# Sharing the squares between two engines, reordering the first loads, and moving GpSimd's subtractions and products in a decoder layer on eight cores

## What was changed

- Squares: ScalarE squares the even tiles of x, VectorE the odd ones (by a product of the tile with itself), and adds the pairs. The last tile's two halves are shared between both engines, and its sum is taken by halves. TensorE does small products of ones in between (`keep_warm`).
- Loads: the eight tiles of x go first, with c behind the first, then the first key weights, and then the columns of constants. Of each pair of modulation rows the scale's comes before the shift's.
- Constant products for the second sub-layer move behind the key projection's loop; the exponential of the first half of the inverse root no longer waits for the logarithm of the second; the table for both is loaded earlier.
- GpSimd: the third and fourth low parts of the value weights wait for the gates. The exponents take one subtraction of 1024 columns for a head and one minimum with zero, where they were 8 instructions of both operations on 128 columns each. The products of decay and keys (`decayed_keys`) move from ahead of the inversion to its end: two heads before the inverse's rows are copied, two after.
- TensorE: the fourth head's key products come two tiles of the value projection earlier.

Left out are the hunks that declare two semaphores.

```diff
--- before.py
+++ after.py
...
@@ -48,7 +48,7 @@
 SH1, SC1, GT1, SH2, SC2, GT2 = (m * KT for m in range(NMOD))
 
 
-ADA_FIRST = [t for k in range(KT) for t in (SH1 + k, SC1 + k)]
+ADA_FIRST = [t for k in range(KT) for t in (SC1 + k, SH1 + k)]
 ADA_ORDER = ADA_FIRST + [m + k for m in (GT1, SC2, SH2, GT2) for k in range(KT)]
 ADA_DVE = 16
 ADA_GT2 = 40
@@ -476,13 +478,13 @@
                     sp.wait_ge(s.ring_used, i - RING - KT + 1)
                 sp.dma_start(ring[i % RING][:, :], wbig[i]).then_inc(s.ring_in[i % RING], 16)
 
-            sp.dma_start(x_t[:, 0, :], x[0]).then_inc(s.x_in[0], 16)
+            for k in range(KT):
+                sp.dma_start(x_t[:, k, :], x[k]).then_inc(s.x_in[k], 16)
+                if k == 0:
+                    sp.dma_start(c_row[0:1, :], c).then_inc(s.c_in, 16)
+            load_wk(0)
             sp.dma_start(col[:, :], cols).then_inc(s.cols_in, 16)
-            sp.dma_start(c_row[0:1, :], c).then_inc(s.c_in, 16)
-            for k in range(1, KT):
-                sp.dma_start(x_t[:, k, :], x[k]).then_inc(s.x_in[k], 16)
             sp.dma_start(ba_raw[:, :, :], wba).then_inc(s.ba_in, 16)
-            load_wk(0)
             for i in range(ADA_SLOTS):
                 load_ada(i)
             load_wk(1)
@@ -573,33 +575,40 @@
                                ba_split[:, :, 0:2 * NH].bitcast(F32), ALU.subtract).then_inc(s.ba_lo, 1)
             for j in range(NH):
                 pool.wait_ge(s.wv_hi, j + 1)
+                if j == 2:
+                    pool.wait_ge(s.gate_dve, 10)
                 pool.tensor_tensor(wv_lo[:, j, :, :], wv_raw[:, j, :, :], wv_hi[:, j, :, :].bitcast(F32),
                                    ALU.subtract).then_inc(s.wv_lo, 1)
 
 
-            def exponents(dst, hd, n, part):
-                at = hd * TT + n
-                return pool.tensor_scalar(dst, dec[:, hd, n, part], gate_sums[:, at:at + 1], 0.0, ALU.subtract, ALU.min)
+            def exponents(dst, src, sums, count):
+
+                pool.tensor_tensor(dst, src, sums.to_broadcast([P, count, P]), ALU.subtract).then_inc(s.decay_diff, 1)
 
             pool.wait_ge(s.grid, 2)
             pool.wait_ge(s.k_mm, NH)
+            sums_by_head = gate_sums[:, :].rearrange("p (h t) -> p h t", t=TT)
             for i in range(NH):
+                hd = KO[i]
                 pool.wait_ge(s.gate_bc_in[i], s.gate_bc_base[i] + 16)
-                for n in range(TT):
-                    ins = exponents(lt[:, KO[i], n, :], KO[i], n, slice(0, P))
-                ins.then_inc(s.decay_step, 1)
-            for hd in range(NH):
-                exponents(att_dec[:, hd, 0:2], hd, TT - 2, slice(P - 2, P))
-                ins = exponents(att_dec[:, hd, 2:OUT], hd, TT - 1, slice(0, P))
-            ins.then_inc(s.decay_step, 1)
+                exponents(lt[:, hd, :, :], dec[:, hd, :, :], sums_by_head[:, hd, :].unsqueeze(2), TT)
+                pool.wait_ge(s.decay_diff, i + 1)
+                pool.tensor_scalar(flat(lt[:, hd, :, :]), flat(lt[:, hd, :, :]), 0.0, None, ALU.min).then_inc(s.decay_step, 1)
+            exponents(att_dec[:, :, 2:OUT], dec[:, :, TT - 1, :], sums_by_head[:, :, TT - 1:TT], NH)
+            pool.tensor_tensor(att_dec[:, :, 0:2], dec[:, :, TT - 2, P - 2:P],
+                               sums_by_head[:, :, TT - 2:TT - 1].to_broadcast([P, NH, 2]),
+                               ALU.subtract).then_inc(s.decay_diff, 1)
+            pool.wait_ge(s.decay_diff, NH + 2)
+            pool.tensor_scalar(flat(att_dec[:, :, :]), flat(att_dec[:, :, :]), 0.0, None, ALU.min).then_inc(s.decay_step, 1)
             pool.wait_ge(s.decay_exp, NH + 1)
             pool.tensor_tensor(att_dec[:, :, 0:2], att_dec[:, :, 0:2],
                                causal[:, P - 2:P].unsqueeze(1).to_broadcast([P, NH, 2]), ALU.mult)
             pool.tensor_tensor(att_dec[:, :, 2:OUT], att_dec[:, :, 2:OUT],
                                causal[:, :].unsqueeze(1).to_broadcast([P, NH, P]), ALU.mult).then_inc(s.decay_masked, 1)
 
-            pool.wait_ge(s.k_silu, NH)
-            for hd in range(NH):
+            def decayed_keys(hd):
+
+                pool.wait_ge(s.k_silu, NH)
                 pool.wait_ge(s.egb, 2 + hd + 1)
                 pool.tensor_tensor(kg[:, hd, :, :].rearrange("p t n -> p (t n)"),
                                    kg[:, hd, :, :].rearrange("p t n -> p (t n)"), k_t[:, hd, :],
@@ -613,16 +622,22 @@
                 ins.then_inc(s.diag_ready, 1)
                 pool.wait_ge(s.diag_ready, diag[0])
 
-            pool.wait_ge(s.kg_ready, NH)
+            pool.wait_ge(s.decay_masked, 1)
             pool.wait_ge(s.lt_ready, NH)
             for b in range(1, NB):
                 in_turn(pool.memset(lt[quarter(b), :, :, 0:b * SUB], 0.0))
+            pool.wait_ge(s.inverse_step, N_LANE)
+            decayed_keys(0)
+            decayed_keys(1)
+            pool.wait_ge(s.kg_ready, 2)
             pool.wait_ge(s.rows_moved, 2)
             in_turn(pool.memset(low[quarter(0), :, :, SUB:HALF], 0.0))
             pool.wait_ge(s.inverse_rows, 1)
             for g in range(GROUPS):
                 for b in (3, 2, 1, 0):
                     in_turn(pool.tensor_copy(lt[quarter(b), :, group(g), quarter(b)], inv_rows[quarter(b), :, group(g), :]))
+            decayed_keys(2)
+            decayed_keys(3)
 
 
             def weights(first, width):
@@ -665,16 +680,18 @@
         @block.scalar
         def _(act):
             act.preload_act_table_set(SILU)
-            for k in range(KT):
-                if k == 1:
-                    act.wait_ge(s.c_ready, 1)
-                    act.activation(c_act[:, :], bank(0, 2), ACT.Silu).then_inc(s.c_ready, 1)
+            for k in range(0, KT, 2):
                 act.wait_ge(s.x_in[k], 16)
                 if k >= 4:
                     act.wait_ge(s.x_pair, k // 2 - 1)
-                    if k % 2:
-                        act.wait_ge(s.x_stat, k // 2 - 1)
                 act.activation(sq[k % 4][:, :], x_t[:, k, :], ACT.Square).then_inc(s.x_sq, 1)
+                if k == 2:
+                    act.wait_ge(s.c_ready, 1)
+                    act.activation(c_act[:, :], bank(0, 2), ACT.Silu).then_inc(s.c_ready, 1)
+                    act.preload_act_table_set(LN_EXP)
+            act.wait_ge(s.x_in[KT - 1], 16)
+            act.wait_ge(s.x_stat, 2)
+            act.activation(sq[3][:, 0:BANK], x_t[:, KT - 1, 0:BANK], ACT.Square).then_inc(s.x_sq, 1)
 
             def wk_high(k):
                 act.wait_ge(s.wk_in[k % 3], 16 * (k // 3 + 1))
@@ -686,25 +703,23 @@
             act.wait_ge(s.ba_in, 16)
             act.activation(ba_split[:, :, 0:2 * NH], ba_raw[:, :, :], ACT.Copy).then_inc(s.ba_hi, 1)
             act.wait_ge(s.consts, 1)
-            act.preload_act_table_set(LN_EXP)
             for half in range(2):
                 cs = slice(half * BANK, (half + 1) * BANK)
                 act.wait_ge(s.x_stat, KT // 2 + half)
                 act.activation(sq[0][:, cs], bank(6 + half), ACT.Ln, bias=eps_col[:, 0:1],
                                scale=1.0 / D).then_inc(s.x_ln, 1)
-            for half in range(2):
-                cs = slice(half * BANK, (half + 1) * BANK)
                 act.wait_ge(s.x_ln, half + 1)
                 act.activation(sq[0][:, cs], sq[0][:, cs], ACT.Exp, scale=-0.5).then_inc(s.x_rstd, 1)
 
             def mod_early(k):
-                act.wait_ge(s.ada_dve, 2 * k + 2)
+                act.wait_ge(s.ada_dve, 2 * k + 1)
                 act.activation(scale1[:, k:k + 1], mod[:, SC1 + k:SC1 + k + 1], ACT.Identity,
                                bias=mod_bias[:, k:k + 1], scale=col[:, C_N1 + k:C_N1 + k + 1]).then_inc(s.mod1, 1)
+                act.wait_ge(s.ada_dve, 2 * k + 2)
                 act.activation(shift1[:, k:k + 1], mod[:, SH1 + k:SH1 + k + 1], ACT.Identity,
                                bias=col[:, C_ADAB + SH1 + k:C_ADAB + SH1 + k + 1]).then_inc(s.mod1, 1)
 
-            act.wait_ge(s.mod_base, 4)
+            act.wait_ge(s.mod_base, 2)
             mod_early(0)
             for k in range(KT):
                 if k < KT - 1:
@@ -1046,25 +1061,35 @@
                                                    in1=h_hi[:, k, part].bitcast(F32), op0=ALU.add, op1=ALU.subtract)
                 ins.then_inc(s.h_lo, 1)
 
+            for j in range(KT // 2):
+                a, b, odd = sq[(2 * j + 1) % 4], sq[2 * j % 4], x_t[:, 2 * j + 1, :]
+                dve.wait_ge(s.x_in[2 * j + 1], 16)
+                if j == 1:
+                    dve.wait_ge(s.c_ready, 1)
+                if j >= 2:
+                    dve.wait_ge(s.x_stat, j - 1)
+                if j < KT // 2 - 1:
+                    dve.tensor_tensor(a[:, :], odd, odd, ALU.mult).then_inc(s.x_odd, 1)
+                    dve.wait_ge(s.x_odd, j + 1)
+                    dve.wait_ge(s.x_sq, j + 1)
+                    dve.tensor_tensor(a[:, :], a[:, :], b[:, :], ALU.add).then_inc(s.x_pair, 1)
+                else:
```

(49 more changed lines are left out.)

## The program it belongs to

```python
def reference(x, c, ada_w, ada_b, norm1_w, w_in, ...):
    c_act = jax.nn.silu(c)
    mod = (c_act @ ada_w[i] + ada_b[i])[:, None, :]
    sh1, sc1, gt1, sh2, sc2, gt2 = jnp.split(mod, N_MOD, axis=-1)
    h = rmsnorm(x, norm1_w[i]) * (1.0 + sc1) + sh1
    p = h @ w_in[i]
    a_b, a_c, a_x, qkv, z, beta_logit, alpha = jnp.split(p, cut, axis=-1)
    ...
    qkv = jax.nn.silu(causal_dwconv(qkv, conv_qkv_w[i]))
    q, k, v = jnp.split(qkv.reshape(b, l, 3 * DN_HEADS, DN_HEAD_DIM), 3, axis=2)
    beta = jax.nn.sigmoid(beta_logit)
    g = -jnp.exp(a_log[i]) * jax.nn.softplus(alpha + dt_bias[i])
    o = gated_delta_rule(l2norm(q), l2norm(k), v, g, beta)
    ...
    x = x + gt1 * y
    h = rmsnorm(x, norm2_w[i]) * (1.0 + sc2) + sh2
    gate, up = jnp.split(causal_dwconv(h @ w_up[i], conv_ff_w[i]), 2, axis=-1)
    x = x + gt2 * ((jax.nn.silu(gate) * up) @ w_down[i])
    return rmsnorm(x, norm_f_w)

def gated_delta_rule(q, k, v, g, beta):
    g = jnp.cumsum(g, axis=-1)
    decay = jnp.where(causal, jnp.exp(g[..., :, None] - g[..., None, :]), 0.0)
    lower = jnp.where(strict, jnp.einsum('bhncd,bhnsd->bhncs', k * beta[..., None], k) * decay, 0.0)
    sol = lax.linalg.triangular_solve(lower, rhs, left_side=True, lower=True, unit_diagonal=True)
    ...
```

## Where the time went without the edit

| | before |
|---|---|
| median of 3 runs, slowest core | 405.44 us (405.4 to 406.94) |
| profiled execution, span of its slowest core (6) | 417.7 us |
| spans of the eight cores in it | 392.5 to 417.7 us |
| TensorE busy | 380.3 us, 91% |
| VectorE busy | 277.2 us, 66% |
| ScalarE busy | 179.8 us, 43% |
| GpSimd busy | 86.1 us, 21% |

### One profiled run, no edit

How to read it: one execution, slowest core, us unless ns; L and a number is a source line. 1 busy time by engine, 2 the same in 40 slices (tenths; PEclk the granted TensorE clock), 3 DMA queues, 4 the chain that set the end, 5 groups by cost and what they waited for, 6 DMA issues and landing times.

```text
span 417.7 us, 7020 instructions; the slowest of 8 cores (392.5 to 417.7 us)
## 1 busy us (share of the span) xinstructions
PE 380.3 (91%) x2754; PEld 331.4 (79%) x2754; DVE 277.2 (66%) x535; ACT 179.8 (43%) x358; POOL 86.1 (21%) x101
## 2 busy tenths in 40 slices
PE   8759999899989709998999998989999999999992
PEld 6227777688868606997999998979999999998991
DVE  0389997994669987553369775356577775563655
ACT  2774458456173001655335333344433343333434
POOL 3200006319989105610017200000000000000000
PEclk9699999989999967899799999999888888888887
DMA  7988990051800600559979975999999999990001
GB/s 233 319 260 232 265 319 0 0 146 62 249 2 0 201 0 2 154 181 296 321 286 333 309 256 211 299 344 340 340 290 322 337 342 343 308 335 5 0 2 50
DMA packets 24851, 86.64 MB, mean 207 GB/s; under 512 B 2897, under 2 KB 4081, under 8 KB 24818
## 3 DMA queue, kind: packets, MB, share of 16 engines
q1 hardware_dynamic: 22658, 78.32, 58.0%
q10 hardware_dynamic: 2160, 7.87, 5.9%
HBM read 85.64 MB, written 0.54 MB: 206 GB/s over the span
## 4 chain that ended last, share of the span: by engine, by line
PE 77%; DVE 16%; ACT 3%; issue 3%; POOL 0%; ACTq 0%; DVEq 0%; POOLq 0%
PE ps L1804 23%; PE ps L1622 6%; PE ps L1411 5%; PE ps L1412 5%; PE ps L1415 5%; DVE inv_lanes L1208 4%; PE ps L1688 4%; DVE sub_tmp L1204 3%; PE ps L1431 3%; PE ps L1432 3%; PE ps L1440 3%; PE ps L1405 2%; PE ps L1490 2%; PE ps L1544 2%; DVE ada_late L1029 2%
## 5 line engine op out<-in xcount | busy, mean ns | idle before, releaser
L1804 PEld LDWEIGHTS ps<-h,ring 128*128 128x128 f32 x704 | 96.5, 218 | 4.3 <-issue 1.7
L1804 PE MATMUL ps<-h,ring 128*128 128x130 f32 x704 | 97.6, 304 | 0.9 <-DVE h L1314 0.9
L1622 PE MATMUL ps<-h_ext,rest_raw 128*128 128x130 f32 (+2 forms) x320 | 43.0, 287 | 0.0
L1622 PEld LDWEIGHTS ps<-h_ext,rest_raw 128*128 128x128 f32 x320 | 40.3, 200 | 0.4
L1333 DVE TENSOR_TENSOR down_lo<-ring,down_hi 128x1024 fp32r<-128x1024 f32 x22 | 26.9, 1223 | 8.2 <-ACT down_hi L993 8.2
L1328 DVE SCALAR_TENSOR_TENSOR cu<-ps,col,cu 128x128 f32<-128x128 f32 x44 | 15.4, 351 | 25.3 <-ACT cu L733 24.6
L1029 DVE SCALAR_TENSOR_TENSOR ada_late<-ada_late,c_act 128x1024 f32<-128x1024 f32 x24 | 31.0, 1299 | 0.1
L1411 PE MATMUL ps<-h_hi,wv_hi 128*128 128x512 f32 x64 | 26.7, 417 | 0.0
L1415 PE MATMUL ps<-h_hi,wv_lo 128*128 128x512 f32 x64 | 25.7, 401 | 0.0
L1412 PE MATMUL ps<-h_lo,wv_hi 128*128 128x512 f32 x64 | 25.7, 401 | 0.0
L582 POOL TENSOR_SCALAR lt<-dec,gate_sums 128x128 f32<-128x128 f32 x32 | 22.1, 713 | 15.5 <-DMA dec<-grid_dram 15.5
(11 more groups left out here) (283 smaller groups left out, 755.0 us busy)
## 6 DMA issues: line engine op xcount, KB each, us to landing
ring<-wbig_in SPq DMA_DIRECT2D x74, 512.0 KB, 10.4
ada_late<-ada_in SPq DMA_DIRECT2D x24, 512.0 KB, 7.6
ada_early<-ada_in SPq DMA_DIRECT2D x16, 512.0 KB, 6.7
rest_raw<-wrest_in ACTq DMA_DIRECT2D x15, 512.0 KB, 5.9
x_t<-x_in SPq DMA_DIRECT2D x8, 512.0 KB, 8.9
ada_gate<-ada_in SPq DMA_DIRECT2D x8, 512.0 KB, 8.3
rest_raw<-wrest_in SPq DMA_DIRECT2D x5, 512.0 KB, 7.4
wv_raw<-wv_in SPq DMA_DIRECT2D x4, 512.0 KB, 8.9
```

Source lines behind the costliest of these rows:

```text
L1622: mm = pe.matmul(bank(rest_bank(i))[:, lo:EXT], rest_raw[REST_SLOT[i]][:, k, :], h_ext[:, k, lo:EXT], start=(k == 0), stop=(k == KT - 1))
L1804: mm = pe.matmul(dst[:, 0:OUT], w[:, k, :], h2[:, k, :], start=(k == 0), stop=(k == KT - 1))
```

## Expected

Three stretches that add up were taken to bound the kernel: the ways to the first projection and to the inversion, and the inversion. 3 + 3 + 3 + 7 - 1.5 = 14.5 us, less about 1 us: 405.4 - 13.5 = 392 us, range 385 to 398.

## On the chip

Change in run time: -2.6%.

The kernel after takes 396.1 us (median of 5 runs, 394.6 to 400.6), the kernel before 405.4 us. The ratio is 0.974, with a 95% interval of 0.971 to 0.978, or 9 to 12 us less. The forecast was 392 us.

What follows compares the result with a forecast made beforehand.

Steps and rivals of the forecast that it cites:

- in the inversion: VectorE's products of the inversion's second column, slow under GpSimd's key products, were to be fast once those moved: about 7 us.
- The side: The kernel after against the kernel before: faster with chance 0.96, same 0.02, slower 0.02.
- The first stretch: Way to the first projection: squares on two engines, last tile by halves, statistic directly behind x's last tile: 3 us less.
- The second stretch: Way to the inversion: gates no longer slowed by GpSimd's value weights, 3 us; exponents 6 us shorter, 3 of them counted.
- The price of the moved products: Behind the inversion: the moved key products meet the transposes and convolutions there, costing 1 to 2 us.
- Behind the inversion: From the inversion's end on: everything should move along with the gain, less about 1 us for stalls.

## Review

### Why the prediction was right on the whole and where its steps failed

The prediction said 392 us, 385 to 398, from three gains (3 us on the way to the first projection, 6 us on the way to the inversion, 7 us in the inversion), less 2.5 us for collisions of the moved products and stalls behind. The kernel went from 405.4 us to 396.1 us (ratio 0.974, 0.971 to 0.978). The side and the range were right; the sum was 4 us too large. Term by term it was further off than that: 9 us were forecast up to the inversion and 3.1 us came, the inversion was right, and the sum was helped by a price behind the inversion that was not paid.

**The main cause, sized rightly.** The kernel is faster above all because GpSimd's products of decay and keys no longer run beside the inversion's first columns. Before, VectorE's four operations on the first two columns took 8.0 us, where the next took 0.25 us each; on seven of the eight cores each ended within 0.1 us of one of GpSimd's four products. After, they take 0.19 to 0.22 us each, and the inversion takes 25.5 us instead of 32.7 us, 7.2 us less; the prediction had said 7. With nothing but those products moved, the inversion took 25.6 us, nothing ahead of it had changed, and the kernel went from 405.4 us to 399.3 us (ratio 0.988, 0.984 to 0.992). TensorE's wait ahead of the inverse's rows fell from 12.3 us to 5.2 us, in the kernel after and with the products moved alone, so the gain was let through, as the prediction said. Of the kernel's 9.3 us this one move gave 6.1 us by the medians, and about half by the ratios (1.2 of 2.6 per cent).

It could be seen in the trace of the kernel before that it was the products and not GpSimd's being busy: beside its clearing of `lt`, which only writes, VectorE's products with two inputs took 0.25 us. The Trainium skill, "SBUF — State Buffer", section "Who interferes with whom", states it as a rule: a VectorE instruction with two inputs in SBUF contends with a GpSimd instruction that reads SBUF, not with one that only writes it. The traces here agree on both halves (2.3 us beside the products, 0.25 us beside the clearing).

**The first stretch: 3 us forecast, nothing measured.** The prediction followed the chain of squares, pair sums and statistic, took its wait for the gain, and said that the statistic "should follow the last tile of x directly". The statistic did come sooner: ScalarE began the inverse root at 21.6 us instead of 23.6 us and the first scale at 24.0 us instead of 26.0 us (all by the cores' medians), 2 us where 3 had been forecast. Then the loads took it back, whose queues were busy for 0.89 of the first 30 us after and 0.87 before, each on its slowest core. VectorE first had to work on a row of the modulation that landed at 24.1 us, so the first normalized half came only 1.0 us sooner, at 25.4 us. And the next step on ScalarE was the high part of the second key weights, which landed at 27.3 us, 0.7 us later than before. So the first high part of h began at 27.8 us after and 27.4 us before, and the key projection ended at 71.0 us and 70.8 us. The step that failed is that the chain alone sets the first projection: the prediction had not looked at which load each engine awaits next. With the whole first stretch put back the kernel took 396.2 us, as with it. With the second key weights loaded ahead of two rows that are needed later, the first high part began at 25.3 us and the key projection ended at 68.9 us, 1.9 us sooner than before, and the kernel took 392.1 us. The shorter chain and the moved load give this together: in the kernel before the first high part began only 0.9 us behind the first normalized half, as it did with the load moved.

**The second stretch: 6 us forecast, 3 us measured at the inversion's start.** The two slow operations of the gates did go from 2.3 and 2.4 us to 0.18 us each. The collision did not vanish altogether: VectorE's low part of the last key weights now began 0.1 us behind GpSimd's first subtraction of the value weights instead of 0.02 us ahead of it, and took 3.38 us instead of 1.22 us. The first convolution of the keys began 3.7 us sooner. But TensorE, with its products to do in between, reached the gates' sums only 1.4 us sooner. The exponents were mis-sized: the minimum over 1024 columns was guessed at 1.5 us and took 2.77 us, so a head went from 5.5 us to 4.7 us and not to 3.9 us. The last system was ready 5.2 us sooner all the same, and 2.1 us of that were lost again because TensorE's program has value products ahead of the turning into lanes, and it was busy for 16.91 of 17 us there (core 2). With this stretch put back the inversion began at 119.5 us instead of 116.8 us, and the kernel took 396.6 us.

**The price of the moved products: up to 2 us forecast, none seen.** The turning back took 2.04 us beside them and 1.99 us without them, and from it to the first joining products it was 12.2 us after and 12.4 us before. From the inversion's end to the MLP it was even 1.0 us less than before; what gave that is not traced, and it differs by up to 4.4 us between cores of one execution.

**Behind the inversion: everything was to move along, less about 1 us for stalls.** In the traces the MLP began 11.3 us sooner and took 3.2 us longer, 124.9 us instead of 121.7 us at the full clock. Its queues are full (share 0.99) at 332 to 341 GB/s before and after, so it has little to spare; after, the rows for the gate behind the MLP landed late, VectorE waited for them 5.7 to 8.4 us on the eight cores in place of 3.8 to 5.2 us on the four cores before, and TensorE idled behind it. That the loads cost the kernel after about 3 us is shown: with 2.9 MB less to load the MLP took 121.2 us and the kernel 392.2 us, beside 124.1 us and 396.8 us for the kernel after on the same chip, and TensorE's idle time in the MLP's first 80 us fell from 0.7 to 2.4 us to nothing. The Trainium skill, "HBM Reference", section "Specifications (TRN2)", gives about 358 GB/s for a core when both of a pair stream; the 332 to 341 GB/s here lie just under it.

That they cost the kernel before less is not shown. Its MLP was traced only while four other cores ran at 0.81 of the clock. With fewer bytes its traced cores gained 0.5 us; but in the one execution at the full clock on all cores its median core ended after 397.0 us, beside 399.1 to 401.9 us with all bytes. And the median core of the kernel before ended after 398.2 to 402.5 us in 17 executions at the full clock, and that of the kernel after in eight after 389.3 to 391.4 us: about 9 to 11 us between them, where the MLP began 11.3 us sooner. So the MLP gave back between nothing and 3 us, and the 1 us of the forecast lies inside. With the key products' place alone the MLP took 122.2 us though it began 9.4 us sooner, but this was the fastest of four executions.

**The account.** For the median core of the two traces it is 3.1 us gained up to the inversion (forecast 9), 7.2 us in it (7), 1.0 us gained behind it (where the forecast took off 1.5), and 3.2 us given back in the MLP (1): 8.1 us, where the medians of the kernels differ by 9.3 us. So the forecast of 13.4 us was too large by 6 us ahead of the inversion, and partly by luck not more in the sum: the price that was not paid hid 2.5 us of it. That the kernel with fewer bytes took the 392 us of the forecast is chance.

### What to carry to other kernels

Before a chain of computation is shortened at a kernel's start, look up which load each in-order engine awaits next: here 2 us were gained on the chain and lost at once to loads queued behind rows that were not yet needed, and the gain came through only when one load was moved as well. A cheap engine's work is best placed by what it holds up, not by when its inputs are ready: GpSimd's reads beside VectorE's chain of small two-input operations cost 7 us, and the same work at the chain's end cost nothing that the traces show. Where a later stage runs with full queues, part of an earlier gain may be lost there; moving the waits for late loads off the engine that feeds the stage is the next thing to try, which no run here did.

### What the runs showed of the hardware that was not expected

- What GpSimd's reads hold up is narrow. VectorE's convolution taps over 1023 columns, which read one operand from PSUM and one from SBUF, took 3.92 us for three beside GpSimd's wide subtractions as without them, and a system's eight products (PSUM and SBUF) 2.16 us. A transposition of 1024 columns with one input took 2.04 us beside a GpSimd product, against 1.99 us. But a product of 31 columns with both inputs in SBUF took 2.3 us in place of 0.19 us, and a `tensor_scalar` of 32 columns 2.31 us in place of 0.18 us. A subtraction of 1024 columns with both inputs in SBUF took 3.38 us in place of 1.22 us when it began 0.1 us behind GpSimd's, and 1.22 us when it began 0.02 us ahead of it.
- On GpSimd the one-input minimum over 1024 columns (2.77 us) is slower than the two-input subtraction with a broadcast operand (1.90 us) and the two-input product in place (2.37 us).
- The MLP's lower clock, 0.81 or 0.82 of full, made it 139 us long instead of 122 us, and it then hid the loads: on the four cores of the kernel before at that clock VectorE did not wait for the rows of the last gate at all, and on the four at the full clock for 3.8 to 5.2 us. The four slower cores were 0, 1, 6 and 7, two of each die.
